# A hybrid encoder layer on 8 cores: the conv input turned on TensorE, a new order of the first chunks, and four MLP weight pieces cast on their way in

**Trace summary.** How to read it: one execution, slowest core, us unless ns; L and a number is a source line. 1 busy time by engine, 2 the same in 40 slices (tenths; PEclk the granted TensorE clock), 3 DMA queues, 4 the chain that set the end, 5 groups by cost and what they waited for, 6 DMA issues and landing times.

```text
span 1039.2 us, 14550 instructions; the slowest of 8 cores (985.6 to 1039.2 us)
## 1 busy us (share of the span) xinstructions
PE 824.5 (79%) x5132; PEld 462.7 (45%) x5132; DVE 493.4 (47%) x636; ACT 417.2 (40%) x595; POOL 186.5 (18%) x123
## 2 busy tenths in 40 slices
PE   1637984681778208567999999999999999999996
PEld 0313452350454106243555555555555555555553
DVE  7793372461384504743564145622573257415223
ACT  2661731830726504352753147223643265404311
POOL 4580130230204201220230012100120013001100
PEclk9778996895879658977999999999999999999998
DMA  9919599499499898384694457625692649344352
GB/s 246 282 14 103 135 150 135 95 95 155 98 86 156 116 144 150 35 172 147 187 264 184 162 166 272 250 100 164 203 338 85 183 159 333 118 162 166 105 174 101
DMA packets 90085, 165.96 MB, mean 160 GB/s; under 512 B 32544, under 2 KB 68768, under 8 KB 79776
## 3 DMA queue, kind: packets, MB, share of 16 engines
q1 hardware_dynamic: 76208, 142.53, 47.6%
q0 software_dynamic: 13808, 22.51, 19.2%
HBM read 167.88 MB, written 36.44 MB: 197 GB/s over the span
## 4 chain that ended last, share of the span: by engine, by line
PE 60%; DMA 16%; DVE 8%; ACT 6%; issue 6%; POOL 2%; SPq 0%; DVEq 0%; ACTq 0%; POOLq 0%
PE ps L530 20%; PE ps L509 18%; PE ps L346 7%; DMA r<-xT 7%; PE ps L431 6%; DMA xall<-v_turn 4%; DMA v_turn<-xall 4%; PE ps L411 3%; DVE ti L910 3%; PE ps L380 2%; DMA r<-yc_spill 1%; PE ps L333 1%; ACT L547 1%; DVE ti L904 1%; POOL r L1249 1%
## 5 line engine op out<-in xcount | busy, mean ns | idle before, releaser
L530 PE MATMUL ps<-r 128*128 128x424 bf16 (+1 forms) x1280 | 231.9, 342 | 3.9 <-DVE r L1163 3.9
L509 PE MATMUL ps<-hn,r 128*128 128x424 bf16 (+1 forms) x1280 | 233.8, 342 | 0.4 <-ACT hn L692 0.3
L346 PE MATMUL ps<-hn,r 128*128 128x424 bf16 (+1 forms) x640 | 130.0, 362 | 63.9 <-DVE xall L971 48.4
L530 PEld LDWEIGHTS ps<-r 128*128 128x128 bf16 x1280 | 125.0, 98 | 108.1 <-issue 5.5
L509 PEld LDWEIGHTS ps<-hn,r 128*128 128x128 bf16 x1280 | 124.7, 98 | 104.1 <-issue 2.0
L1163 DVE TENSOR_TENSOR r<-r 128x424 bf16<-128x424 f32 (+1 forms) x120 | 83.5, 707 | 100.4 <-ACT r L822 100.3
L822 ACT ACTIVATE r<-ps 128x424 f32<-128x424 f32 (+1 forms) x160 | 81.2, 521 | 121.0 <-PE ps L509 101.4
L346 PEld LDWEIGHTS ps<-hn,r 128*128 128x128 bf16 x640 | 64.4, 102 | 124.1 <-issue 80.4
L1312 POOL TENSOR_TENSOR r<-r 128x424 bf16<-128x424 f32 (+1 forms) x40 | 43.3, 1082 | 425.0 <-ACT r L822 425.0
L411 PE MATMUL ps<-xall,r 128*128 128x106 bf16 (+2 forms) x720 | 40.4, 224 | 46.2 <-DMA xall<-v_turn 42.6
L431 PE MATMUL ps<-r 128*128 128x424 bf16 (+1 forms) x320 | 60.7, 352 | 10.9 <-DMA r<-yc_spill 10.9
(11 more groups left out here) (119 smaller groups left out, 859.4 us busy)
## 6 DMA issues: line engine op xcount, KB each, us to landing
r<-wup_b SPq DMA_DIRECT2D x40, 1024.0 KB, 6.7
r<-wdn_b SPq DMA_DIRECT2D x40, 1024.0 KB, 5.1
xall<-xT SPq DMA_DIRECT2D x6, 1696.0 KB, 16.4
wup_b<-w_up POOLq DMA_DIRECT2D x8, 1024.0 KB, 25.6
wdn_b<-w_dn POOLq DMA_DIRECT2D x8, 1024.0 KB, 31.1
xall<-xT SPq DMA_DIRECT2D x4, 1680.0 KB, 18.0
yT<-xall SPq DMA_DIRECT2D x3, 1696.0 KB, 10.6
r<-w_in_b SPq DMA_DIRECT2D x4, 768.0 KB, 24.6
```

The lines of the kernel that those rows point to most:

```text
L346: ins = e.matmul(b[:, :n], lhsT=w_in[:, k, m * 128:(m + 1) * 128], rhs=buf[:, k, :n], start=(k == 0), stop=(k == 7))
L509: ins = e.matmul(b[:, :n], lhsT=wu[U % 4][:, k, mi * 128:(mi + 1) * 128], rhs=hn[:, k, :n], start=(k == 0), stop=(k == 7))
L530: ins = e.matmul(b[:, :n], lhsT=wd[U % 3][:, k, :], rhs=hT[:, k, :n], start=(k == 0), stop=(k == 31))
```

**Timings so far.**

| | us |
|---|---|
| median of 3 runs | 1048.05 (1045.22 to 1055.86) |
| the profiled execution | 1040.71 |
| its span, first to last instruction of its slowest core (5) | 1039.2 |
| spans of its eight cores | 985.6 to 1039.2 |
| busy in the span: PE, VectorE (DVE), ScalarE (ACT), GpSimd (POOL) | 824.5, 493.4, 417.2, 186.5 |

**Computes.**

```python
hn = _rmsnorm(x, norm_mix)
z = hn @ w_in                                   # 1024 -> 2048
xr, gate, glu_v, glu_g = jnp.split(z, ...)      # 512 each
xr_c, new_conv = _causal_dwconv(xr, conv_state, rnn_conv_w, rnn_conv_b)   # 4 taps
hr, new_h = _rglru(xr_c, h_state, ...)          # gates, then h = a*h + b over time
y_rnn = hr * jax.nn.gelu(gate)
v = glu_v * jax.nn.sigmoid(glu_g)
vc, new_dw = _causal_dwconv(v, dw_state, dw_w, dw_b)                      # 31 taps
y_conv = jax.nn.silu(_layernorm(vc, ln_conv_g, ln_conv_b))
mix = jnp.concatenate([_rmsnorm(y_rnn, ...), _rmsnorm(y_conv, ...)], axis=-1)
x = x + mix @ w_out
x = x + jnp.square(jax.nn.relu(_rmsnorm(x, norm_mlp) @ w_up)) @ w_down    # 1024 -> 4096 -> 1024
```

**Patch.**

1. **The turn on PE.** `turn(h)` takes four PSUM tiles, one for each of the four 128-channel tiles of v. In each, 16 groups of columns are filled by matmuls of v's four phases with a 0/1 matrix, a shifted window of `pick`, which carries 32 channels to 32 other partitions; the four phases add into one group. ScalarE copies each tile into V (`turned`). The DRAM buffer, its semaphores and `turn_v` are gone. GpSimd's factor 0.5 goes into eye32 instead of the table.

```diff
-                e.wait_ge(d_v, 64 * (c + 2) if c < NM - 1 else 64 * (c + 3))
...
+            def turn(h):
+                n = (HALO if h == 0 else MCH[h - 1][1]) // 4
+                if h == 0:
+                    e.wait_ge(v_pick, 5)
+                for t in range(4):
+                    b = bank("tv", h, t)
+                    e.wait_ge(v_glu, 4 * h + t + 1)
+                    for j in range(4):
+                        for o, w, _ in upieces(h - 1) if h > 0 else [(0, n, 0)]:
+                            for p in range(4):
+                                ins = e.matmul(b[:, j * n + o:j * n + o + w], lhsT=pick[:, j, 96 - 32 * p:224 - 32 * p],
+                                               rhs=(vst if h > 0 else vst_h)[:, t, 4 * o + w * p:4 * o + w * p + w], start=(p == 0), stop=(p == 3))
+                    ins.then_inc(p_tv, 1)
...
+            def turned(h):
...
+                    for o, w, i in upieces(h - 1):
+                        ins = e.activation(out=V[:, 4 * t:4 * t + 4, 8 + i:8 + i + w], in_=b[:, :, o:o + w], func=AF.Copy)
+                    ins.then_inc(a_v, 1)
```

```diff
-        tiles = t_statP(0) + t_xrP(0) + t_conv4(0) + t_gates(0) + t_statP(1) + t_xrP(1) + t_statH(0) + t_statH(1) + t_conv4(1)
+        tiles = t_statP(0) + t_xrP(0) + t_statH(1) + t_statH(0) + t_conv4(0) + t_gates(0) + t_xrH(0)
+        tiles += t_glu(0) + t_glu(1) + t_statP(1) + t_xrP(1) + t_turn(0) + t_turn(1) + t_conv4(1) + t_gates(1)
...
+            build_wp(0, 6)
+            e.wait_ge(d_x[0], 16)
             load_xp(1)
...
+            e.wait_ge(a_wgt, 4)
+            e.wait_ge(v_wgt, 4)
+            cast_weights(1)
+            build_wp(8, 16)
```

```diff
+DIR_UP, DIR_DN = (4, 7), (3, 6)
...
+            def direct_wu(U):
+                if U % 8 in DIR_UP and U < 8 * NM:
+                    e.wait_ge(p_up, 4 * (U - 3))
+                    e.dma_start(out=wu[U % 4].rearrange("p a b -> p (a b)"), in_=wup_d[U % 8], max_dma_last_dim=16384).then_inc(d_du[DIR_UP.index(U % 8)], 16)
...
+            def direct_wd(U):
+                if U % 8 in DIR_DN and U < 8 * NM:
+                    e.wait_ge(p_dn, U - 2)
...
                     e.tensor_tensor(out=hT[:, f, :n], in0=t_relu[F % 3][:, :n], in1=t_relu[F % 3][:, :n], op=ALU.mult).then_inc(g_h2, 1)
+                    direct_wu(F // 4 + 4)
...
+                for m in range(8):
+                    direct_wd(8 * c + m + 3)
```

More of the change, by code:

```diff
@@ L292, in build_program @@
                     tiles += t_conv4(c + 6)
-                if f == 6 and c == 0:
+                if f == 2 and c == 0:
+                    tiles += t_ln(NM - 1)
+                if f == 13 and c == 0:
                     tiles += [(("rC", NM - 1), (a_lrk, NM))]
-                if f == 18 and c == 0:
+                if f == 20 and c == 0:
                     tiles += [(("sM", 0), (a_lrm, 1))]
@@ L733, in _ @@
                 e.wait_ge(d_xs[i], 16)
-                e.activation(out=xP[0][:, 4 * i:4 * i + 4, :n], in_=xst[i][:, :, :n], func=AF.Copy).then_inc(a_xp, 1)
+                e.activation(out=sqP[:, 4 * i:4 * i + 4, :n], in_=xst[i][:, :, :n], func=AF.Square).then_inc(a_sqp, 1)
+            for k in range(1, 8, 2):
+                fold_wa(k)
             rstd_p(0)
+            square_h(1)
+            square_h(0)
+            rstd_h(1)
+            rstd_h(0)
             for j in range(4):
@@ L744, in _ @@
                 exp_a(0, j)
-            fold_wb(4)
-            rstd_p(1)
-            fold_wb(5)
-            square_h(0)
-            rstd_h(0)
-            fold_wb(6)
-            fold_wb(7)
-            sqrt_m(0)
-            square_h(1)
-            rstd_h(1)
+            for k in range(1, 8, 2):
+                fold_wb(k)
+            sqrt_m(0)
+            tables(SET_EXP)
+            for j in range(4):
+                glu_tanh(0, j)
+            for j in range(4):
+                glu_tanh(1, j)
+            rstd_p(1)
+            turned(0)
+            turned(1)
+            for k in range(1, 8, 2):
+                fold_wgt(k)
             for j in range(4):
                 conv_bias(1, j)
+            tables(SET_SILU)
+            for j in range(4):
+                gate_tanh(1, j)
             for i in range(NM):
@@ L1092, in _ @@
                 conv_cast(0, j)
+            norm_h(1)
             fold_wb(0)
-            square_p(1)
-            gate_u(0)
-            fold_wb(1)
-            xr_p(1)
-            fold_wb(2)
-            fold_wb(3)
-            norm_h(0)
+            fold_wb(2)
+            norm_h(0)
+            gate_u(0)
+            xr_h(0)
+            e.wait_ge(v_wb, 1)
+            e.memset(pick, 0.0).then_inc(v_pick, 1)
+            e.wait_ge(v_pick, 1)
+            for j in range(4):
+                e.tensor_copy(out=pick[32 * j:32 * j + 32, j, 96:128], in_=ident[32 * j:32 * j + 32, 32 * j:32 * j + 32]).then_inc(v_pick, 1)
+            fold_wb(4)
+            fold_wb(6)
+            for j in range(4):
+                glu(0, j)
+            square_p(1)
             gate_b(0)
@@ L1103, in _ @@
             carry(0)
-            norm_h(1)
+            for j in range(4):
+                glu(1, j)
+            xr_p(1)
+            for k in range(0, 8, 2):
+                fold_wgt(k)
             for j in range(4):
@@ L1141, in _ @@
                     carry(r)
+                    if i > 0:
+                        y_conv(i - 1)
                     for j in range(4):
                         conv_cast(r + 1, j)
+                elif i > 0:
+                    y_conv(i - 1)
                 conv_bias31(i)
@@ L1391, in load_wd @@
             def load_wd(U):
-                if U >= 8 * NM:
+                if U >= 8 * NM or (U >= 3 and U % 8 in DIR_DN):
                     return
```

432 lines of the change are left out of this document (230 added, 202 removed).

**Effect.** New time over old: 0.928, so faster.

The changed kernel takes **975.28 us** (970.05 to 978.27, 4 runs); the kernel before took 1049.39 beside it (1045.22 to 1055.86, 4 runs). The ratio is 0.928, with an interval of 0.922 to 0.935. The profiled execution took 970.05 us, with a span of 968.5. The forecast was 941, its range 905 to 985: the gain is 74 us where 107 were foretold. Times and ratios go by the fast runs of each kernel; on the later chips only two or three of the 7 to 11 runs of the kernel before are fast, so a ratio there rests on few runs and shows less gain than the median of all of them would.

A forecast was written before the change was run, and what follows sets the result against it. The front was taken to wait on loads and the turn, the MLP to be bound by PE. 1039.2 - 12 - 92 - 4 - 10 + 12 = 933, scaled to the median: 941 us, range 905 to 985.

The forecast's parts named there:

- rival A: Iterations 1 to 3: DMA binds them, half of the 81.8 returns as waits for xT; 982 us, chance 0.18.
- the signs named ahead: Marks of being right: first up-projection near 370, iterations 50 to 60 us, GLU waits within 5, closer spans, MLP 550 to 565.
- The 24 gained: Prologue: PE's waits for chunk 0's square and normalised form and around the first turn go, 24 us.
- the 7 for the tables: Prologue: charge for eight GpSimd table products now behind the last folded weight, between 0 and 22 us.
- waits of 81.8: Iterations 1 to 3: waits from the late prefill load and the DRAM turn, 14.70 + 25.52 + 41.57 us, go.
- the 1 us for "late next": Iterations 1 to 3: 1 us kept for VectorE's chain from norm to casts being late before the layer-norm sums.
- The 7.0 for rC: Iterations 1 to 3: the phase sum rC moves behind the turn, which covers 7.0 us of its waits.
- the 13.1: Iterations 1 to 3: three waits of the short convolution go because the prefill product xrb comes early, 13.1 us.
- the 9.1 for rC: Iteration 4: the longest wait for the phase sum rC, 9.1 us, goes.
- 2.4 us late per chunk: MLP: direct loads come 2.4 us late once in each of five chunks, +12 us in all.
- a share of 0.88: Front: about 328 us of DMA work in 371 us, a share of 0.88 against 0.80 before; fits thinly.
- Rivals B, C and D: B: only the longest wait goes, 995 us, 0.10; C: direct loads late, slower, 0.04; D: no change, 1048 us, 0.04.

The follow-up runs named there:

- all ahead: The changed kernel with all sixteen MLP pieces cast ahead as before and no direct load: 987.5 and 989.6 us, ratio 0.975.

**Why the prediction was right in its course and short in its sizes.**

The time fell as forecast and lies in the range, but part of that is luck. 975 us is nearer to rival A's 982 than to the forecast's 941, although of A's waits for xT only ScalarE's 3.64 us came; the first up-projection began at 395, not near 370, and the MLP took 571 us, not 550 to 565. Of the signs named ahead the iterations of 60 us, the GLU matmuls' wait of 2.2 us and the closer spans came.

**Up to the first depthwise convolution (-12, measured -3.7).** The 24 gained are real: with the tables out of the way the stage ends at 113.4, which is 24.0 under the 137.4 of before, with the turn in it for which I had taken 5 off. The term that failed is the 7 for the tables. I placed their cost in their being late for the convolution. They were never late; they stopped VectorE's casts, on which the gates hang, and that and the queue behind them cost 20.3. The Trainium skill has a rule on this ("SBUF — State Buffer", SBUF: two separate sides): GpSimd and a VectorE instruction in a two-port mode, or with two inputs in SBUF, take a shared pair of ports by an exclusive lock, for a whole instruction, and the other one blocks. The trace of the cast agrees that it is all or nothing: it lasts 17.0 us over all eight products (16.68 / 8 = 2.09 each), so it did not even get in between two of them. The instruction with two inputs in SBUF did get in (L987, 2.60 us). The runs show which work is held and for how long; that the ports are the cause no run of this case tests. I had not put VectorE's work beside GpSimd's in time for the new order, though the order of the changed kernel would have shown them side by side.

**Iterations 1 to 3 (-92, measured -82.4).** The waits of 81.8 went as said, and the turn's matmuls cost 3.5 to 4.3 us each time where I had 3.1. The term that was too small is the 1 us for "late next": PE waits 18.9 us for the square of the main chunk (L637: 6.46, 2.87 and 9.59 in the three iterations), which stands on ScalarE behind silu and gelu, and these behind VectorE's layer norm, in iteration 1 behind the load of xT too, and 9.5 more for the tanh of the GLU (L685: 2.97, 3.37 and 3.16). Before, the same two took 6.3 and 3.0. The 7.0 for rC had not gone either, 5.8 are left (L421 behind VectorE), and 1.4 of the 13.1 lay in the prologue. So PE waits 34.2 us in all, where the sum left 12.7 of the 113.6 of before. An error the other way hid more than half of this: PE's busy time, which I had grow by 9.3, fell from 149.1 to 145.9 with 11.6 of turn in it, as its granted clock went from 0.76 to 0.92. The forecast had that only in its low end. An iteration takes 60.0, not 57. I had named VectorE's part of that chain, but gave it a price without adding up its rows.

**Iteration 4 and the tail (-14, measured -6.6).** With the last layer norm back ahead of the MLP the stage takes 5.7 more (89.0), so by leaving it out the tail gained about that. The load of the conv half is no longer waited for. But iteration 4 begins with a wait of 4.45 us for VectorE's casts, and of the 9.1 for rC that I had booked as gone 8.9 are still there: the same matmuls wait for gelu (L706) to free their bank, where they waited for the squares.

**The MLP (+12, measured +22.2).** Here the sign was right and the reason wrong. I charged 2.4 us late per chunk to the direct loads. They land after 9.9 and 10.5 us, against my 11.5, and PE waits 0.2 us for them once in the whole MLP; of the other cores one waits 1.5. The fit of the Trainium skill that was weighed ahead ("DMA: Bandwidth & Descriptors", Anatomy of one DMA) gives an estimate of 6.8: too short for these loads, but what it would mean here, all in time, is what came. All 22 are in chunk 0 (62.3 and 68.9 us, before 48.4 and 61.1), while the other four chunks take 440.2, before 439.7. I had called the layer norm that moves there the same PE work as before. It is, but the up-projection has no room beside it: it waits 8.9 us for ScalarE and VectorE (L739, L605 and L1079), and the spill that comes later with it pushes the gate chunk's load back. Moving it back recovered 10 us of the up-projection and nothing of the time; with SyncE's order changed as well the MLP is 8.5 shorter and the stage ahead of it 5.7 longer, so little is left of this repair.

**The DMA work and rival A.** I had a share of 0.88 for the front; it is 0.79, 0.79 and 0.65, and of waits for xT in the iterations ScalarE's 3.64 us are left. The four casts taken out of the front are worth 12 to 16 us (all ahead), by one load's issue in iteration 4, a gain that the sum had only as room in the engines. On the longer pieces the Trainium skill's rule of turns by packets ("DMA: Bandwidth & Descriptors", Queues, rings and completion order) spoke against the change. The time shows no difference; the wait of 3.64 us is gone with short pieces, for which the later front may be the reason as well.

**What made the gain.** The forecast took the turn and the late prefill load for 81.8 us of separate waits. The runs show that they are one behind the other: to give the kernel before the early load alone gains nothing, since the turn is then waited for; to take the early load from the changed kernel loses 30 to 34. That the turn had to go to PE for it is not borne out. Through DRAM, in the new order and with four casts fewer in the front, it cost 5.8 us of waits, and the kernel with it was 13 ahead in one order of the work; in another it waited 27.7 and was 7 behind. What speaks for PE's turn is that no full DMA queue can hold it up. What exactly shortened the DRAM turn from 42.6 us of waits to 5.8, the four casts, the spills moved by an iteration or the place of the other loads, is open: no run separates them.

**Rivals B, C and D** did not come: what ScalarE and VectorE hold in iterations 1 to 3 is 34 us (18.9 + 9.5 + 5.8), no direct load was late by more than 0.2 us on this core, and the time fell by 7%.

**What to carry to other kernels.**

When a change puts GpSimd's elementwise work beside VectorE's, look at what VectorE does in that stretch, and keep a run of GpSimd instructions off casts that PE waits for. Where the run is moved, look at what is queued behind it on GpSimd: here that was a copy, and cost 8.0 us. Two waits of which each hides the other are worth little one by one, so price them by what remains when one goes. Work moved off the critical path takes its transfers along: follow the queue that issues them, since the wait turns up there.

**What the runs showed of the hardware that was not expected.**

- An f32 to bf16 cast of 128x416 on VectorE, 0.37 us alone (the median of the four), lasted 17.0 us beside eight GpSimd products of 2.09 us, and some 8 beside four. It ended each time with GpSimd's run, not with one instruction. VectorE instructions that read PSUM (0.58 us each) or two tiles of SBUF (2.60 us, median 1.91) ran to their end inside such a run.
- In a stretch with the DMA engines full a store of 424 KB landed after 43.5 us, and in other runs SyncE needed 20.75 us to issue a spill of eight DMAs and 21.75 for one load of 848 KB. Stores of the same size landed after a median of 5.5 us in the kernel before and of 14.0 in the first kernel with the new order and the turn through DRAM, so the price of this round trip is not set by its size.
- Casting loads of 2 MB of f32 into SBUF landed after 9.9 and 10.5 us in the MLP, and w_out's, two issued together in the kernel before, after 17.0.
